# The last projection of a two-block network computed with tokens on the partitions instead of features

### What does this kernel compute?

```python
D_MODEL, SEQ = 2048, 256

def rms_norm_2(x, g):
    y = x * lax.rsqrt(jnp.mean(x * x, axis=-1, keepdims=True) + 1e-6)
    return y * g

def mla_mixer(h, ...):
    ...
    o = chunk_causal_attention(q_nope, q_rope, k_nope, k_rope, v)
    y = o.reshape(B, S, MLA_WIDTH) * jax.nn.silu(z)
    return y @ w_out                       # (256, 2048) @ (2048, 2048)

def second_block(x, c, ...):
    for i in range(2):
        ...
        x = x + gate[:, None, :] * rms_norm_2(y, post_g[i])
    return x
```

### Which lines change?

The last projection is computed by the routine for token-major outputs: an output block has 128 tokens on the partitions and 512 features along the free axis, the activations are the stationary operand, and four blocks of features times two groups of tokens make eight units. A piece of weights now holds 512 input rows by 512 output columns. ScalarE squares each unit straight out of PSUM and accumulates the row sums; VectorE copies it to SBUF. The reciprocal root is one number per token; it scales the identity to a diagonal matrix per token group, and matmuls with that diagonal turn the result back to feature-major and scale it at once. One VectorE step per chunk reads it from PSUM, multiplies by the gain and adds the residual. GpSimd has no part in it any more, and the output leaves in eight transfers instead of four. Left out of the diff below are declarations of buffers and semaphores, a size table and the argument that lets the token routine take its source.

```diff
--- before.py
+++ after.py
@@ -65,9 +65,10 @@
 
 COLUMNS = {"ka": (8, 1), "qa": (8, 1), "oa": (8, 1), "qb": (8, 1), "kb": (8, 1), "w_out": (16, 1),
            "w_up0": (2 * FH, 1), "w_down0": (16, 2), "w_up1": (2 * FH, 1), "w_down1": (16, 2), "sgu_u": (SC, 1),
-           "sgu_z": (SC, 1), "sgu_out": (16, 2), "lat": (8, 1), "mla_z": (16, 1), "mla_out": (16, 1)}
-TOKENS = {"va": 2, "vb": 2, "sgu_v": 8, "mla_v": 4}
-HALVED = ["ka", "qa", "qb", "kb", "oa", "w_up0", "w_up1", "sgu_u", "sgu_z", "sgu_out", "lat", "mla_z", "mla_out"]
+           "sgu_z": (SC, 1), "sgu_out": (16, 2), "lat": (8, 1), "mla_z": (16, 1)}
+TOKENS = {"va": 2, "vb": 2, "sgu_v": 8, "mla_v": 4, "mla_out": 4}
+PARTS = {"mla_v": 1}
+HALVED = ["ka", "qa", "qb", "kb", "oa", "w_up0", "w_up1", "sgu_u", "sgu_z", "sgu_out", "lat", "mla_z"]
 W_IN = ["ka", "qa", "va", "qb", "kb", "vb", "oa"]
 STAGES = W_IN + ["w_out", "w_up0", "w_down0", "w_up1", "w_down1", "sgu_v", "sgu_u", "sgu_z", "sgu_out", "lat", "mla_z",
                  "mla_v", "heads", "mla_out"]
@@ -121,10 +122,10 @@
 
 
 PAIRS = KC // 2
-NORMS = ["norm2", "final", "post0", "post1"]
+NORMS = ["norm2", "final", "post0"]
 ADDED = {n: (PAIRS - 1) * (i + 1) for i, n in enumerate(NORMS)}
 SQUARED = {n: PAIRS * (i + 1) for i, n in enumerate(NORMS)}
-SUMS = {n: i + 1 for i, n in enumerate(["norm1", "norm2", "final", "finalg", "post0", "pre1", "kv", "q", "post1"])}
+SUMS = {n: i + 1 for i, n in enumerate(["norm1", "norm2", "final", "finalg", "post0", "pre1", "kv", "q"])}
 H_NORMS = ["norm1", "norm2", "pre0", "pre1"]
 
 
@@ -477,20 +486,18 @@
                     sp.wait_ge(piece_done, q - SLOTS + 1)
                 src = a["w_in"][q] if stage in W_IN else a[stage][j]
                 sp.dma_start(raw[:, q % SLOTS, 0:elems(q)], src).then_inc(slot_full[q % SLOTS], 16)
-            for g in range(4):
-                sp.wait_ge(x_ready, 4 + g + 1)
-                sp.wait_ge(x_pool, 4 + g + 1)
-                sp.dma_start(a["out"][:, 4 * g * T:4 * (g + 1) * T], flat(x[:, 4 * g:4 * g + 4, :])).then_inc(out_done, 16)
-            sp.wait_ge(out_done, 4 * 16)
+            for p in range(PAIRS):
+                sp.wait_ge(out_ready, p + 1)
+                sp.dma_start(a["out"][:, 2 * p * T:2 * (p + 1) * T], flat(x[:, 2 * p:2 * p + 2, :])).then_inc(out_done, 16)
+            sp.wait_ge(out_done, PAIRS * 16)
 
 
         @block.gpsimd
         def _(pool):
-            for y_, first in ((y0, 0), (y1, 4)):
-                for g in range(4):
-                    pool.wait_ge(y_scaled, first + g + 1)
-                    c = slice(4 * g + 2, 4 * g + 4)
-                    pool.tensor_tensor(x[:, c, :], x[:, c, :], y_[:, c, :], ALU.add).then_inc(x_pool, 1)
+            for g in range(4):
+                pool.wait_ge(y_scaled, g + 1)
+                c = slice(4 * g + 2, 4 * g + 4)
+                pool.tensor_tensor(x[:, c, :], x[:, c, :], y0[:, c, :], ALU.add).then_inc(x_pool, 1)
 
 
         @block.tensor
@@ -915,21 +922,38 @@
 
             def last_heads(kc):
 
-                if kc == 1:
+                if kc == 2:
                     transposes(MH - 2)
                 if kc == 4:
                     values(MH - 2)
-                if kc == 6:
+                if kc == 5:
                     transposes(MH - 1)
                 if kc == 8:
                     values(MH - 1)
                 pe.wait_ge(o_ready, kc + 1)
 
-            column_pair("mla_out", both(h), last_heads)
-            for c in range(2, KC):
-                columns("mla_out", c, both(h))
+            for blk in range(TOKENS["mla_out"]):
+                tokens("mla_out", blk, last_heads if blk == 0 else None)
             fold_group(6)
-            sum_squares("post1")
+
+            def scaled_turn(kc, tt):
+                lo = kc % 2 * T + tt * P
+                return pe.matmul(px[kc // 2 % 4][:, lo:lo + P], y_tok[:, tt, kc * P:(kc + 1) * P], diag[:, tt, :], start=True, stop=True)
+
+            pe.wait_ge(*freed("mla_out", NUSES["mla_out"] - 2))
+            pe.wait_ge(diag_ready, 1)
+            for kc in range(8):
+                scaled_turn(kc, 0)
+            pe.wait_ge(*freed("mla_out", NUSES["mla_out"] - 1))
+            pe.wait_ge(diag_ready, 2)
+            for kc in range(KC):
+                if kc >= 8:
+                    if kc % 2 == 0:
+                        pe.wait_ge(out_ready, kc // 2 - 3)
+                    scaled_turn(kc, 0)
+                mm = scaled_turn(kc, 1)
+                if kc % 2:
+                    mm.then_inc(y_turned, 1)
 
 
         @block.scalar
@@ -1319,13 +1343,24 @@
                     exponents(s - 1)
                 if 2 <= s < MH + 2:
                     turned(s - 2)
-            for c in range(KC):
-                begin("mla_out", c)
-                if c and c % 2 == 0:
-                    pair_squares("mla_out", "post1", c // 2 - 1, flat(y1[:, c - 2:c, :]))
-                first_half("mla_out", c, y1[:, c, :])
-            pair_squares("mla_out", "post1", PAIRS - 1, flat(y1[:, KC - 2:KC, :]))
-            root("post1")
+                if s >= MH:
+                    begin("mla_out", s - MH)
+            act.activation(stat[:, 0, 10:11], ones[:, 0:1], ACT.Sqrt)
+            for blk in range(TOKENS["mla_out"]):
+                for j in range(3 if blk == 0 else 0, 4):
+                    begin("mla_out", 4 * blk + j)
+                for tt in range(TT):
+                    if tt == 0:
+                        act.wait_ge(tokens_0, TBASE["mla_out"] + blk + 1)
+                    else:
+                        act.wait_ge(piece_done, piece("mla_out", 4 * blk + 4))
+                    if blk + tt:
+                        act.wait_ge(y_sq, TT * blk + tt)
+                    act.activation(sq_out[:, :], bank("mla_out", TT * blk + tt)[:, :], ACT.Square,
+                                   accum_out=stat[:, tt, blk:blk + 1]).then_inc(y_sq, 1)
+            for tt in range(TT):
+                act.wait_ge(y_ms, tt + 1)
+                act.activation(stat[:, tt, 6:7], stat[:, tt, 5:6], ACT.Sqrt).then_inc(y_std, 1)
 
 
         @block.vector
@@ -1847,14 +1882,37 @@
                     probabilities(s - 1)
                 if s >= 3:
                     head_low(s - 3)
-            clear_squares()
-            for c in range(KC):
-                begin("mla_out", c)
-                if c and c % 2 == 0:
-                    add_squares("post1", c // 2 - 1)
-                second_half("mla_out", c, y1[:, c, :])
+                if s >= MH:
+                    begin("mla_out", s - MH)
+            def copy_out(n):
+                dve.wait_ge(y_sq, n + 1)
+                blk, tt = divmod(n, TT)
+                dve.tensor_copy(y_tok[:, tt, blk * WCOLS:(blk + 1) * WCOLS], bank("mla_out", n)[:, :]).then_inc(freed("mla_out", n)[0], 1)
+
+            blocks_out = TOKENS["mla_out"]
+            for blk in range(blocks_out):
+                for j in range(3 if blk == 0 else 0, 4):
+                    begin("mla_out", 4 * blk + j)
+                if blk < blocks_out - 1:
+                    for tt in range(TT):
+                        copy_out(TT * blk + tt)
+            for tt in range(TT):
+                n = TT * (blocks_out - 1) + tt
+                dve.wait_ge(y_sq, n + 1)
+                chain.link(dve.tensor_reduce(stat[:, tt, 4:5], stat[:, tt, 0:4], AX.X, ALU.add))
+                ts_(stat[:, tt, 5:6], stat[:, tt, 4:5], 1.0 / D, EPS, ALU.mult, ALU.add).then_inc(y_ms, 1)
+                copy_out(n)
+                dve.wait_ge(y_std, tt + 1)
+                chain.link(dve.reciprocal(stat[:, tt, 7:8], stat[:, tt, 6:7]))
+                ts_(diag[:, tt, :], ident[:, :], stat[:, tt, 7:8], None, ALU.mult).then_inc(diag_ready, 1)
             take_group(6)
-            post("mla_out", "post1", 1, G1, y1)
+            chain.link(tt_(gain[:, 4, :], pcols("post", KC, KC), mods[:, G1 * KC:(G1 + 1) * KC], ALU.mult))
+            for kc in range(KC):
+                if kc % 2 == 0:
+                    dve.wait_ge(y_turned, kc // 2 + 1)
+                ins = stt(x[:, kc, :], px[kc // 2 % 4][:, kc % 2 * T:(kc % 2 + 1) * T], gain[:, 4, kc:kc + 1], x[:, kc, :], ALU.mult, ALU.add)
+                if kc % 2:
+                    ins.then_inc(out_ready, 1)
 
 
 def constants():
@@ -2004,7 +2062,7 @@
     head = np.concatenate([uq, swapped, ukv[:, :, :NOPE]], axis=2)
     heads = head.reshape(4, P, MH, HEADW).transpose(2, 1, 0, 3).reshape(MH, P, -1)
     d["heads"] = heads
-    d["mla_out"] = blocks(i["mla_w_out_2"][0])
+    d["mla_out"] = wide_blocks(i["mla_w_out_2"][0])
     return {n: np.ascontiguousarray(v, dtype=f) for n, v in d.items()}
```

More of the change, by code:

```diff
@@ L79 @@
     elif _name in TOKENS:
-        NPIECES[_name], NUSES[_name] = (1 if _name == "mla_v" else 4) * TOKENS[_name], TT * TOKENS[_name]
+        NPIECES[_name], NUSES[_name] = PARTS.get(_name, 4) * TOKENS[_name], TT * TOKENS[_name]
         _t += TOKENS[_name]
@@ L252, in build @@
         zo = work("zo", [P, MH, T], 8192)
```

(14 more changed lines are left out.)

### What does the profiler show before the change?

How to read it: one execution, slowest core, us unless ns; L and a number is a source line. 1 busy time by engine, 2 the same in 40 slices (tenths; PEclk the granted TensorE clock), 3 DMA queues, 4 the chain that set the end, 5 groups by cost and what they waited for, 6 DMA issues and landing times.

```text
span 2511.2 us, 32567 instructions
## 1 busy us (share of the span) xinstructions
PE 2378.7 (95%) x13222; PEld 2061.5 (82%) x13222; DVE 2019.2 (80%) x2496; ACT 1117.4 (44%) x1376; POOL 11.4 (0%) x12
## 2 busy tenths in 40 slices
PE   3599999998999999999998999999999998999996
PEld 3588887887888888888886888888888886888985
DVE  8999998899888788878787888688777776785765
ACT  1243434635454434554444444544544333455642
POOL 0000000000000000000000000000000000000000
PEclk9699999999999999999999999999999998999998
DMA  9889766685777688767685888767777773664442
GB/s 392 330 320 340 252 210 219 225 313 201 261 261 254 228 291 297 242 241 244 228 275 172 321 312 297 264 211 238 253 254 265 262 273 116 244 218 151 134 167 102
DMA packets 118437, 620.20 MB, mean 247 GB/s; under 512 B 13328, under 2 KB 14608, under 8 KB 75536
## 3 DMA queue, kind: packets, MB, share of 16 engines
q1 hardware_dynamic: 69984, 446.30, 50.9%
q10 hardware_dynamic: 48304, 171.82, 19.0%
HBM read 615.98 MB, written 2.10 MB: 246 GB/s over the span
## 4 chain that ended last, share of the span: by engine, by line
PE 72%; DVE 20%; DMA 3%; ACT 3%; issue 1%; ACTq 0%; POOL 0%; SPq 0%; POOLq 0%; DVEq 0%
PE pm L534 24%; PE pm L535 12%; PE ps L534 12%; DVE w_lo L1342 7%; PE ps L535 6%; DVE acc L1355 4%; DMA ada<-in_ada 2%; PE pm L573 2%; PE pm L574 2%; PE pm L575 2%; ACT w_hi L945 2%; PE ps L574 1%; PE ps L575 1%; PE ps L573 1%; DVE nt L1437 1%
## 5 line engine op out<-in xcount | busy, mean ns | idle before, releaser
L1342 DVE TENSOR_TENSOR w_lo<-raw,w_hi 128x2048 fp32r<-128x2048 f32 (+2 forms) x412 | 891.9, 2165 | 274.8 <-ACT w_hi L945 272.9
L945 ACT ACTIVATE w_hi<-raw 128x2048 fp32r<-128x2048 f32 (+2 forms) x412 | 746.7, 1813 | 382.3 <-DMA raw<-in_w_down 120.6
L534 PE MATMUL pm<-h,w_hi 128*128 128x512 f32 x2494 | 884.5, 398 | 4.5 <-DVE w_lo L1342 4.2
L535 PE MATMUL pm<-h,w_lo 128*128 128x256 f32 x2494 | 699.3, 280 | 0.0
L534 PEld LDWEIGHTS pm<-h,w_hi 128*128 128x128 f32 x2494 | 468.5, 188 | 120.5 <-issue 9.4
L535 PEld LDWEIGHTS pm<-h,w_lo 128*128 128x128 f32 x2494 | 471.5, 189 | 0.2
L1355 DVE SCALAR_TENSOR_TENSOR acc<-ada,csil,acc 128x512 f32<-128x512 f32 x600 | 449.7, 749 | 12.5
L534 PE MATMUL ps<-h,w_hi 128*128 128x512 f32 x1282 | 455.6, 398 | 1.1 <-DVE w_lo L1342 1.0
L535 PE MATMUL ps<-h,w_lo 128*128 128x256 f32 x1282 | 359.2, 280 | 0.0
L534 PEld LDWEIGHTS ps<-h,w_hi 128*128 128x128 f32 x1282 | 240.6, 188 | 61.2 <-issue 4.1
L535 PEld LDWEIGHTS ps<-h,w_lo 128*128 128x128 f32 x1282 | 242.0, 189 | 0.1
(11 more groups left out here) (384 smaller groups left out, 2978.2 us busy)
## 6 DMA issues: line engine op xcount, KB each, us to landing
ada<-in_ada ACTq DMA_DIRECT2D x320, 512.0 KB, 5.4
raw<-in_w_up SPq DMA_DIRECT2D x88, 1024.0 KB, 5.0
raw<-in_w_in SPq DMA_DIRECT2D x56, 1024.0 KB, 5.2
raw<-in_w_down SPq DMA_DIRECT2D x64, 704.0 KB, 5.0
raw<-in_sgu_v SPq DMA_DIRECT2D x32, 1024.0 KB, 5.2
raw<-in_sgu_u SPq DMA_DIRECT2D x32, 1024.0 KB, 5.0
raw<-in_sgu_z SPq DMA_DIRECT2D x32, 1024.0 KB, 4.9
raw<-in_sgu_out SPq DMA_DIRECT2D x32, 1024.0 KB, 5.0
```

The source lines that it names most:

```text
L534: pe.matmul(dst[:, :], wh[:, k, :], hl, start=(kc == 0), stop=False, skip_group_check=True)
L535: mm = pe.matmul(dst[:, 0:T], wl[:, k, :], hi, start=False, stop=last, skip_group_check=True)
L945: act.activation(w_hi[:, q % HSLOTS, 0:n], raw[:, q % SLOTS, 0:n], ACT.Copy).then_inc(hi_ready, 1)
L1342: tt_(w_lo[:, q % SLOTS, 0:n], raw[:, q % SLOTS, 0:n], whole(w_hi[:, q % HSLOTS, 0:n]), ALU.subtract).then_inc(lo_ready, 1)
```

### How fast was the old version?

| what | before |
| --- | --- |
| median of 3 runs | 2514.96 us (2513.64 to 2518.17) |
| the profiled execution | 2513.22 us, span 2511.2 us |
| mean granted TensorE clock | 0.98 |
| TensorE matmul busy | 2378.7 us (95%) |
| VectorE busy | 2019.2 us (80%) |
| ScalarE busy | 1117.4 us (44%) |
| GpSimd busy | 11.4 us |
| read from HBM | 615.98 MB, 246 GB/s over the span |

### What did the forecast say?

TensorE was taken to bound the kernel up to the tail; 2515.0 less 1.5 us (projection pace) less 8.3 us (shorter tail) gave 2505.2 us, 8 in 10 between 2501.0 and 2509.5.

### Did it help?

Change in run time: -0.37%.

The kernel after took 2505.82 us (median of 7 runs, 2500.83 to 2507.5), the kernel before 2514.96 us (median of 7 runs, 2509.08 to 2518.17). The ratio is 0.9963 with a 95% interval of 0.9953 to 0.9973: 9.3 us faster, between 6.8 and 11.8.

The account below looks back on a forecast made before the run.

Parts of the forecast that it names:

- Where the time is won: Whole change: 8.3 us saved in the tail after the last matmul, 1.5 us in the pace of the last projection.
- What shortens the tail: Tail: sum of squares, 1.76 us reciprocal, two Vector passes and a GpSimd add leave the chain; 14.0 us instead of 22.3.
- The pace of the projection: Last projection: 128 triples of 512-column matmuls take 87.0 us, against about 88.5 for 256 old pairs; 1.5 us saved.
- The terms of the new tail: After the last matmul: 2.6 us to the diagonal, turns 0.5, Vector steps 7.3, output transfer 3.05, handshakes 0.5; 14.0 us.
- First VectorE step: Start of the tail: square, copy, small steps and diagonal take 2.6 us, then two turns 0.5 us, plus handshakes.
- two turns and handshakes: Tail, between diagonal and first Vector step: two turns of about 0.245 us, 0.5 us, plus 0.5 us of handshakes.
- Sixteen VectorE steps: Last Vector pass in the tail: sixteen steps near 0.45 us each, 7.3 us.
- The store: End of the tail: the output transfer ends 3.05 us after its producer.
- The turns and the clock: Tail: a turn takes about 0.245 us; four per pair, 0.98 us against 0.9, which prefilled banks hide.
- The fear: Tail: turns might run at the lower clock and set the pace, about 18 us of tail, 2509.4 us; no separate chance.
- No new waits in the projection: Last projection: same sixteen weight splits, Scalar and Vector work well below TensorE's, pieces still 5.4 us; no new waits expected.
- the way to 2521 us: Last projection: squares and copies make TensorE wait about 1 us at each of sixteen pieces, 16 us lost; slower given 0.03.

### Why was the prediction right?

The prediction was 2505.2 us, faster, within 2501.0 to 2509.5; measured were 2505.8 us, 9.3 us less than before by the ratio. Direction and size were right, and so was the main mechanism, a shorter tail. That the number came within 0.6 us is partly luck: the terms of the new tail missed in both directions, and unchanged code took 0.9 us more in the profiled execution of the kernel after. "Tail" is here what follows the last projection matmul, from the start of the small matmul sum for the conditioning vector to the end. The steps of the prediction:

**Where the time is won.** The prediction put most of the gain (8.3 of 9.8 us) into the tail behind the last matmul, and this is the main cause: the tail shrank from 22.41 to 13.04 us, 9.37 us. With the token-major projection alone, and the old tail, the tail took 22.50 us and the kernel was only 0.1% faster (ratio 0.9990, interval 0.9981 to 1.0000).

**What shortens the tail.** VectorE's last pass over the 16 chunks fell from 12.33 to 6.36 us and GpSimd's add behind it, 1.34 us, is gone: together 7.31 of the 9.37 us. With scaling and residual add separated again, GpSimd helping as before and all else kept, the tail took 18.44 us, so the single step per chunk carries 5.40 us. The remaining 3.97 us, which the separated version gained as well, are an earlier first step (1.46, with no sum by a matmul with ones and no 1.76 us reciprocal), a shorter last store (0.61; with four transfers restored in the kernel after it was 3.10 instead of 2.45 us), and 1.90 us of VectorE's pass, since the separated scaling reads PSUM and GpSimd does not hold it up (four steps in 1.65 us instead of 2.67). These parts are read from one trace of each kernel: the timed difference between the kernel after and the separated version is 1.8 us with an uncertainty of 3.7, which the 5.40 us just fit.

**The pace of the projection.** Predicted were 1.5 us, from 0.68 us for three matmuls of 512 columns against 0.345 for a pair of 512 and 256. The first traces of each kernel gave 91.02 and 89.38 us for the whole stage, which in both also holds the last attention heads' matmuls: 1.64 us. A second trace of the unchanged kernel before had 92.62 us. So the term was right as read, and it is really 1.6 to 3.2 us: the matmuls that alternate between 512 and 256 columns ran at one of two paces from trace to trace, also in stages that no kernel changed (681 or 694 matmuls in the same 120 us, at a granted clock of 1.00).

**The terms of the new tail.** Predicted were 14.0 us. Measured were 13.04 from the start of the small matmul sum, or 12.86 from the end of the last projection matmul at 2488.24, where the prediction counted. This step was mis-sized in three of its terms, which partly cancelled:
- First VectorE step: 3.1 us after that matmul by the prediction, 3.6 with its handshakes; 4.05 measured. The second diagonal was ready 2.56 us after the matmul (2490.80), where 2.6 were predicted. What failed is the step behind it: two turns and handshakes, 1.0 us together, were to stand between the second diagonal and the first VectorE step, and 1.49 us did. In the chain stand ten turns, 2.48 us, and TensorE was still on the eight of the first token group when the second diagonal came, for the first diagonal had come late too: its root stood behind the last square on ScalarE. With that root moved ahead, the step started 0.82 us earlier, still behind ten turns.
- Sixteen VectorE steps: 7.3 us predicted at 0.45 each, 6.36 measured at 0.40. Their recorded duration is 0.474 us; consecutive steps overlap, and the distance between starts is what counts.
- The store: 3.05 us predicted from a transfer of 512 KB, 2.45 measured with 256 KB.

**The turns and the clock.** A turn (a 128x128 matmul with the diagonal) was put at 0.245 us and took 0.23. The fear that they would run at the lower clock, put at 2509.4 us (18 us of tail make 2509.2 by the prediction's own terms), did not come true: the granted clock was 1.00 throughout the turns, with TensorE idle for only 0.68 us ahead of them. The fear had leaned on the old tail's mean of 0.64, which is a mean over time in which TensorE was done: the granted clock was 1.00 while it worked there and 0.50 after it had stopped.

**No new waits in the projection.** That squares and copies would delay the release of PSUM banks was the way to 2521 us. It did not happen: TensorE was busy for all of the 89.38 us.

**What the sum does not show.** Projection and tail together lost 11.0 us between the first traces (1.64 and 9.37) and 12.7 against the second trace of before (3.24 and 9.42), while the timed difference is 9.3 us with an interval of 6.8 to 11.8. The first traces differ by 10.1 us in all, since the last projection began 0.9 us later in the kernel after (2398.68 against 2397.77). That delay is older than the change: VectorE's scaling steps of the first of the second block's layers already began at 2107.8 us against 2106.9. In the five traces of kernels with the token form the last projection began between 2398.7 and 2403.0, in the three of the feature-major form between 2397.7 and 2397.8. The three that began latest, 2400.7 to 2403.0, are those with 681 matmuls instead of 694 in the unchanged 120 us named above. So at least part of the spread is the two paces of unchanged stages; whether it is by chance that all three slow ones are kernels with the token form, or an effect of where code or data lie, was not tested.

### What carries over to other kernels?

Behind the last matmul of a kernel little is left to overlap with, so count the passes of the busiest engine over the result and the distance between the starts of its steps: here folding the normalisation into a transposing matmul and the gain and residual into the one step that reads PSUM halved a 12 us pass. The Trainium skill, VectorE: DVE Perf Modes, section Rules for kernel authors, says for chained VectorE instructions: "Minimize op *count*"; the trace agrees, with 16 steps in 6.36 us where 20 steps of VectorE and four of GpSimd took 13.67.

A second engine in a pass is a gain only if the first is not held up by it: compare the longest instruction of a group with its median. And a gain of 2 us read from one trace of each kernel should be profiled a second time, for one stage of an unchanged kernel moved by 1.6 us from one trace to the next. Last, cut a stretch finer before reading its mean granted clock: a low mean costs nothing where TensorE has no work.

### What was unexpected of the hardware?

- A VectorE step of 128 x 256 f32 with two tensors in SBUF took 0.477 us, and 1.48 us when it fell under a GpSimd add of 1.44 us. The same size out of PSUM with a scalar per partition took at most 0.484 us beside GpSimd.
- The matmuls alternating between 512 and 256 columns took 91.02, 92.60 and 92.62 us for the same work at a granted clock of 1.00; those of 512 columns alone took 89.37 to 89.40 us in five traces. In an unchanged stretch of 120 us, TensorE busy throughout at 1.00, the alternating form issued 694 or 695 matmuls in five traces and 681 in three.
- A reciprocal of 128 x 256 f32 took 1.76 us where a scalar multiply and add of the same size took 0.42.
